# Partition sums of the mLSTM heads move from TensorE to GpSimd, and the low parts of the mixed rows from GpSimd to VectorE

## The chip, the cores and the metric

The kernel runs as one launch on the 8 cores of one Trainium2 chip. Each core has its own TensorE (matmuls into PSUM), VectorE, ScalarE, GpSimd and a queue on SyncE that issues most of the transfers. Each engine works through its own list of instructions in order and waits on semaphores for the others. The metric is the device time of the slowest core in microseconds.

## The reference, cut to what matters

The model is one step of a hybrid decoder trunk with D = 1024: a mixer (short gated convolution beside four mLSTM heads of 128 columns), cross-attention to a memory of 256 rows, and a SwiGLU feed-forward layer, with a residual around each. The prompt has 2048 tokens; there are 8 decode rows beside it. The change is in the mLSTM heads:

```python
w = einsum('bhld,bhsd->bhls', q, k) * exp(dmat - m_row[..., None])
g = exp(inter - m_row)
num = g[..., None] * einsum('bhvd,bhld->bhlv', C, q) + einsum('bhls,bhsv->bhlv', w, v)
den = g * einsum('bhd,bhld->bhl', n, q) + sum(w, axis=-1)
h = num / maximum(abs(den), exp(-m_row))[..., None]
...
h = h * rsqrt(mean(h * h, axis=-1, keepdims=True) + EPS)
y_ml = sigmoid(o) * (h * g_mh)
out = concatenate([y_conv, y_ml], axis=-1) @ w_out
```

Two of these operations are sums over the 128 columns of a head: the denominator `den` and the mean of `h * h`.

## The kernel before

Each core owns 256 prompt tokens and one decode row. Activations lie transposed, with features on the 128 partitions and 257 or 258 columns (256 tokens, the decode row, a pad). Matmuls are in float32r with both operands split into a high and a low part, three products for each: ScalarE makes the high part of a weight piece (`high`, `w_hi`), VectorE the low part (`low`, `w_lo`), each 128x1024, through rings of four slots. A slot of the raw ring `w_raw` is loaded again by SyncE when its `w_lo` is done.

The program first accumulates the state of the 7 blocks that stand before the own tokens (`kv_tile`), then projects the own tokens, and from about 229 to 312 us of the span works through the four heads (`for h in range(HEADS)` on each engine). After that come the output projection (`out`), the queries (`xq`), cross-attention, `xo`, the feed-forward layer and the final norm. The order on each engine is written out by hand.

In a head, TensorE runs: the projection `o`; `head_scores` (turned keys and values into `b6`, broadcast rows into `b5`, scores into `b4`); the projections `gc`, `hc`, `gb`; `head_mix`; two key tiles of the memory (`mk`); and `head_squares`. `head_mix` makes the numerators in `b7`, then sums `den` over the partitions with a matmul by a matrix of ones into `b5` (L807), then makes the state's update in `b6`. `head_squares` sums the squares of `hh` in the same way into `b4` (L815). Both are float32 matmuls, each of which runs as two.

On VectorE a head runs: the sigmoid of `o` (L1614, L1616); the exponents (L1620); `w_lo` for a later unit; the weights `wmat` (L1627) up to `den` (L1638, L1641, semaphore `vs_done`); `w_lo`; the convolution with `w_lo` in between, up to `mixed` (L1661, L1662); then, after the absolute values of `den` (`abs_done`), the maximum, the reciprocal and the product with the numerators, `hh` (L1668, L1670, L1672); `w_lo`; the new state (L1677); a key tile (L1599) and `w_lo`; then, after `hr_done`, the normalised head into `mixed` (L1606, L1608), the second key tile and `w_lo`.

On ScalarE: `head_exps` (L1162 to L1175), the taking of `gc`, weight splits, the absolute values of the summed `den` into `rden` (L1197, `abs_done`), the high part of `mixed` (`act_high`, L1179), the square of `hh` (L1200, `hsq_done`), and `head_norm`: the logarithm and the exponential of the summed squares (L1183, L1185, `hr_done`).

GpSimd makes in the heads only the eight low parts of the mixed rows, `act_low` (L507). Ahead of them stand the squares of the own rows (45 to 57 us), behind them `final_columns` and `residual_squares("out")` (L488, L491, L493), which square and add up the tiles of the residual for the next norm, then `key_lows` and the low parts of the queries (L542). The transfers of the decode caches, 1 MB each, are issued when the last head's update is done and share the DMA engines with the weight pieces of the out stage.

Of the kernel before, what the change touches and what calls it, by code (L numbers as in the profile page):

```python
# [20 lines left out]
P = 128  # L21
# [118 lines left out]
def trunk(nc, x_pre, x_tok, x_own, mem_x, mem_tok, w_kv, w_st, wg_d, cst_d, mats_d, sel_d, kvb_d, st_conv, st_c, st_n, st_m, kc_d, vc_d,  # L140
          y, o_fin, o_mk, o_mv):
    with ExitStack() as ctx:
# [3 lines left out]
        def sems(names):  # L146
            return [ctx.enter_context(nc.semaphore(n)) for n in names.split()]
# [30 lines left out]
        with ExitStack() as one:  # L178
# [6 lines left out]
            with ExitStack() as heads:  # L185
                k_tok = tensor(heads, "k_tok", [P, TT, P])
                v_tok = tensor(heads, "v_tok", [P, TT, V1])
                vs_tok = tensor(heads, "vs_tok", [P, TT, V1])
                emat = tensor(heads, "emat", [P, 3, P])
                wmat = tensor(heads, "wmat", [P, 3, P])  # L190
                qg = tensor(heads, "qg", [P, OWN])
                g_bc = tensor(heads, "g_bc", [P, OWN])
                e_bc = tensor(heads, "e_bc", [P, W])
                den = tensor(heads, "den", [P, W])
                rden = tensor(heads, "rden", [P, W])
                hh = tensor(heads, "hh", [P, W])
                gcb = tensor(heads, "gcb", [P, WH])
                yc = tensor(heads, "yc", [P, WH])
# [52 lines left out]
        def cut(n):  # L251
# [55 lines left out]
        turned, tok_copied, rows_bc, scored, em_done, e_done, ge_done, weighed, vs_done = sems(  # L307
            "turned tok_copied rows_bc scored em_done e_done ge_done weighed vs_done")
        num_done, upd_done, abs_done, hh_done, hsq_done, hss_done, hr_done, new_state = sems(
            "num_done upd_done abs_done hh_done hsq_done hss_done hr_done new_state")  # L310
# [166 lines left out]
        def _(pool):  # L477
# [26 lines left out]

            def act_low(k, n):
                pool.wait_ge(act_hi_done, n)
                pool.tensor_tensor(act_lo[:, k, :], mixed[:, k, :], act_hi[:, k, :].bitcast(F32), ALU.subtract).then_inc(act_lo_done, 1)  # L507

            for h in range(HEADS):
                act_low(h, 2 * h + 1)  # L510
                act_low(HEADS + h, 2 * h + 2)

# [42 lines left out]
        def _(pe):  # L555
# [238 lines left out]
            def head_mix(h):  # L794
# [10 lines left out]
                pe.matmul(b7[:, P:OWN], v_tok[:, 1, 0:P], w1, start=False, stop=True)  # L805
                pe.matmul(b7[:, DEC:DEC + 1], c_dec[:, h, :], qf[:, h, DEC:DEC + 1], start=True, stop=True)
                pe.matmul(b5[:, 0:OWN + 1], ones, den[:, 0:OWN + 1], start=True, stop=True).then_inc(num_done, 1)  # L807
                for i in range(TT):
                    mm = pe.matmul(b6[:, 0:V1], k_tok[:, i, :], vs_tok[:, i, :], start=i == 0, stop=i == TT - 1)
                mm.then_inc(upd_done, 1)  # L810

            def head_squares(h):
                pe.wait_ge(hsq_done, h + 1)
                pe.wait_ge(weighed, h + 1)
                pe.matmul(b4[:, 0:OWN + 1], ones, rden[:, 0:OWN + 1], start=True, stop=True).then_inc(hss_done, 1)  # L815

            for h in range(HEADS):
                if h:
                    gemm(AT["o", h])
                head_scores(h)  # L820
                gemm(AT["gc", h])
                gemm(AT["hc", h])
                gemm(AT["gb", h])
                head_mix(h)
                gemm(AT["mk", 2 * h])
                gemm(AT["mk", 2 * h + 1])
                head_squares(h)

# [138 lines left out]
        def _(act):  # L967
# [213 lines left out]
            def head_norm(h):  # L1181
                act.wait_ge(hss_done, h + 1)
                st(act.activation(rden[:, 0:OWN + 1], b4[:, 0:OWN + 1], ACT.Ln, scale=1.0 / P, bias=col(C_EPS)))  # L1183
                st.settle()
                act.activation(rden[:, 0:OWN + 1], rden[:, 0:OWN + 1], ACT.Exp, scale=-0.5).then_inc(hr_done, 1)  # L1185

            for h in range(HEADS):
# [7 lines left out]
                highs(AT["gb", h])  # L1195
                act.wait_ge(num_done, h + 1)
                act.activation(rden[:, 0:OWN + 1], b5[:, 0:OWN + 1], ACT.Abs).then_inc(abs_done, 1)  # L1197
                act_high(h, mixed_c, 2 * h + 2)
# [118 lines left out]
        def _(v):  # L1317
# [277 lines left out]
            def mem_keys(m):  # L1595
# [4 lines left out]
                lows_at("mk", m)  # L1600

            def head_memory(h):

# [6 lines left out]
            for h in range(HEADS):  # L1610
# [13 lines left out]
                v.wait_ge(scored, h + 1)  # L1624
                after(v, num_done, h)
                after(v, upd_done, h)
                v.tensor_tensor(wmat[:].rearrange("p i l -> p (i l)"), b4[:, 0:3 * P], emat[:].rearrange("p i l -> p (i l)"), ALU.mult).then_inc(weighed, 1)  # L1627
# [12 lines left out]
                st.settle()  # L1640
                v.tensor_tensor(den[:, P:OWN], den[:, P:OWN], wmat[:, 2, :], ALU.add).then_inc(vs_done, 1)  # L1641
                lows_at("gc", h)

# [13 lines left out]
                for j in (1, 2):  # L1657
# [8 lines left out]

                v.wait_ge(abs_done, h + 1)
                st(v.tensor_tensor(rden[:, 0:OWN + 1], rden[:, 0:OWN + 1], e_bc[:, 0:OWN + 1], ALU.max))  # L1668
                st.settle()
# [7 lines left out]
                v.scalar_tensor_tensor(out=state[:, h, :], in0=state[:, h, :], scalar=g_bc[:, OWN - 1:OWN], in1=b6[:, 0:V1],  # L1677
                                       op0=ALU.mult, op1=ALU.add).then_inc(new_state, 1)
                mem_keys(2 * h)
                head_memory(h)  # L1680
                mem_keys(2 * h + 1)

            def residual(kind, m):
# [284 lines left out]
```

## Time and profile before

| what | value |
|---|---|
| time of the kernel, median of 3 runs | 624.75 us (624.73 to 625.37) |
| the profiled run | 625.65 us |
| span of its slowest core (core 0) | 623.8 us |
| spans of the eight cores | 621.0 to 623.8 us |
| TensorE busy | 612.1 us, 98% of the span |
| VectorE busy | 380.0 us, 61% |
| ScalarE busy | 279.8 us, 45% |
| GpSimd busy | 145.3 us, 23% |
| granted clock of TensorE, mean of core 0 | 0.997 of 2.4 GHz |

The span is counted from the first to the last instruction of a core in one profiled execution; the profiled run's time is a little longer than its span. All rows below are from core 0, the slowest. In them PE is TensorE, PEld its weight loads, DVE VectorE, ACT ScalarE, POOL GpSimd; L807 is line 807 of the kernel, and a tile is named as in the program. `side` stands for the PSUM banks `b4` to `b7`, `gb` for the four banks of the large matmuls.

### The profile page before, as it was taken

What the parts mean: (1) busy time and instruction counts of PE and PEld (TensorE: products, weight loads), DVE (VectorE), ACT (ScalarE), POOL (GpSimd) and SP (SyncE); (2) the same over time, 40 slices, a digit from 0 to 9 for tenths busy, and PEclk for the clock granted to TensorE, in tenths of its full rate; (3) what the DMA queues carried; (4) which work ended last, traced back from release to release, by engine and by line L of the source; (5) the groups of instructions that cost most, each with busy time, mean ns of one, the idle gap of its engine ahead of it and who ended that gap; (6) DMA issues with size and microseconds to landing.
All of it is one profiled execution on the core that took longest, in us unless ns stands there. A gap on an engine that the chain in (4) does not pass through costs nothing.

```text
span 623.8 us, 11281 instructions; the slowest of 8 cores (621.0 to 623.8 us)
## 1 busy us (share of the span) xinstructions
PE 612.1 (98%) x4571; PEld 599.3 (96%) x4571; DVE 380.0 (61%) x707; ACT 279.8 (45%) x491; POOL 145.3 (23%) x140
## 2 busy tenths in 40 slices
PE   8999999999999999999999999999999999999995
PEld 7999999999999999999999988899999999999994
DVE  3756663553677239988867876476555555555552
ACT  4654251240635225564446554455645545454441
POOL 1006000000000000000067710073543443442331
PEclk9999999999999999999999999999999999999998
DMA  7997354413002114534488754275655555566632
GB/s 230 268 324 250 102 152 152 136 48 88 1 2 73 64 18 128 177 136 144 134 266 268 226 152 133 75 238 163 229 173 183 190 172 195 174 201 202 204 106 68
DMA packets 26804, 97.36 MB, mean 156 GB/s; under 512 B 3836, under 2 KB 4476, under 8 KB 25216
## 3 DMA queue, kind: packets, MB, share of 16 engines
q1 hardware_dynamic: 26320, 96.05, 49.2%
q8 instruction: 36, 0.59, 0.4%
q10 hardware_dynamic: 432, 0.59, 0.3%
q14 instruction: 16, 0.13, 0.1%
HBM read 92.93 MB, written 3.69 MB: 155 GB/s over the span
## 4 chain that ended last, share of the span: by engine, by line
PE 90%; POOL 3%; DMA 3%; DVE 1%; ACT 1%; issue 0%; SPq 0%; DVEq 0%; POOLq 0%
PE gb L558 56%; PE gb L570 8%; PE gb L571 7%; PE gb L572 7%; PE side L601 2%; DMA w_raw<-w_st 2%; POOL mk_lo L524 2%; PE side L901 1%; PE gb L630 1%; PE side L558 1%; DMA w_raw<-w_kv 1%; POOL r_tmp L493 1%; PE side L630 0%; PE side L570 0%; PE side L571 0%; PE side L572 0%
## 5 line engine op out<-in xcount | busy, mean ns | idle before, releaser
L992 ACT ACTIVATE w_hi<-w_raw 128x1024 fp32r<-128x1024 f32 x129 | 135.9, 1056 | 96.8 <-PE gb L558 88.6
L1329 DVE TENSOR_TENSOR w_lo<-w_raw,w_hi 128x1024 fp32r<-128x1024 f32 x128 | 165.8, 1302 | 14.4 <-ACT w_hi L992 14.0
L558 PE MATMUL gb<-xn_hi,w_hi 128*128 128x258 f32 (+1 forms) x584 | 166.2, 285 | 0.0
L558 PE MATMUL gb<-xn_lo,w_hi 128*128 128x258 f32 (+1 forms) x584 | 164.1, 282 | 0.0
L558 PE MATMUL gb<-xn_hi,w_lo 128*128 128x258 f32 (+1 forms) x576 | 163.6, 284 | 0.0
L558 PEld LDWEIGHTS gb<-xn_lo,w_hi 128*128 128x128 f32 x584 | 110.2, 189 | 0.1
L558 PEld LDWEIGHTS gb<-xn_hi,w_hi 128*128 128x128 f32 x584 | 109.8, 188 | 0.2
L558 PEld LDWEIGHTS gb<-xn_hi,w_lo 128*128 128x128 f32 x576 | 108.4, 188 | 0.0
L570 PE MATMUL gb<-wkv_hi,xp_hi 128*128 128x352 f32 (+1 forms) x300 | 98.7, 329 | 0.0
L571 PE MATMUL gb<-wkv_hi,xp_lo 128*128 128x352 f32 (+1 forms) x300 | 96.1, 320 | 0.0
L572 PE MATMUL gb<-wkv_lo,xp_hi 128*128 128x352 f32 (+1 forms) x300 | 95.5, 318 | 0.0
L507 POOL TENSOR_TENSOR act_lo<-mixed,act_hi 128x258 fp32r<-128x258 f32 x8 | 6.8, 849 | 252.2 <-ACT act_hi L1179 252.2
L1015 ACT ACTIVATE xp_hi<-x_raw,cst 128x256 fp32r<-128x256 f32 x64 | 29.4, 502 | 65.4 <-PE gb L572 60.8
L570 PEld LDWEIGHTS gb<-wkv_hi,xp_hi 128*128 128x128 f32 x300 | 56.5, 188 | 0.6
L571 PEld LDWEIGHTS gb<-wkv_hi,xp_lo 128*128 128x128 f32 x300 | 56.5, 188 | 0.0
L572 PEld LDWEIGHTS gb<-wkv_lo,xp_hi 128*128 128x128 f32 x300 | 56.4, 188 | 0.0
L548 POOL TENSOR_TENSOR hid<-gate,up 128x258 f32<-128x258 f32 x22 | 35.9, 1633 | 63.7 <-DVE up L1816 55.2
L558 PE MATMUL gb<-h_hi,w_hi 128*128 128x258 f32 x176 | 49.7, 283 | 0.0
L558 PE MATMUL gb<-h_hi,w_lo 128*128 128x258 f32 x176 | 49.7, 282 | 0.0
L558 PE MATMUL gb<-h_lo,w_hi 128*128 128x258 f32 x176 | 49.6, 282 | 0.0
L558 PE MATMUL gb<-act_hi,w_hi 128*128 128x258 f32 x128 | 36.7, 287 | 0.6 <-DVE w_lo L1329 0.6
L558 PE MATMUL gb<-act_hi,w_lo 128*128 128x258 f32 x128 | 36.0, 281 | 0.0
(297 smaller groups left out, 1125.5 us busy)
## 6 DMA issues: line engine op xcount, KB each, us to landing
w_raw<-w_st SPq DMA_DIRECT2D x129, 512.0 KB, 4.0
x_raw<-x_pre SPq DMA_DIRECT2D x13, 512.0 KB, 9.9
tok<-x_tok SPq DMA_DIRECT2D x6, 1024.0 KB, 14.4
w_raw<-w_kv SPq DMA_DIRECT2D x7, 512.0 KB, 8.5
x<-x_own SPq DMA_DIRECT2D x1, 1040.0 KB, 15.8
tok<-x_tok SPq DMA_DIRECT2D x2, 512.0 KB, 11.6
tok<-mem_tok SPq DMA_DIRECT2D x1, 1024.0 KB, 7.0
x_raw<-mem_x SPq DMA_DIRECT2D x2, 512.0 KB, 7.8
```

Source lines behind the costliest of these rows:

```text
L493: ins = pool.tensor_tensor(dst, dst, sq[:, 0:n], ALU.add)
L507: pool.tensor_tensor(act_lo[:, k, :], mixed[:, k, :], act_hi[:, k, :].bitcast(F32), ALU.subtract).then_inc(act_lo_done, 1)
L524: pool.tensor_tensor(mk_lo[:, m, :], mem_k[:, m, :], mk_hi[:, m, :].bitcast(F32), ALU.subtract).then_inc(mk_lo_done, 1)
L548: pool.tensor_tensor(hid[:, f % 2, :], gate[:, f % 2, :], up[:, f % 2, :], ALU.mult).then_inc(hid_done, 1)
L558: mm = pe.matmul(out, a, b, start=first and i == 0, stop=last and i == len(pairs) - 1)
L570: pe.matmul(bank[:, 0:c1 - c0], hi, wkv_hi[:, k, c0:c1], start=k == 0, stop=False)
L571: pe.matmul(bank[:, 0:c1 - c0], lo, wkv_hi[:, k, c0:c1], start=False, stop=False)
L572: mm = pe.matmul(bank[:, 0:c2 - c0], hi, wkv_lo[:, k, c0:c2], start=False, stop=k == KT - 1)
L601: mm = pe.matmul(st_banks[h // 2][:, h % 2 * V1:h % 2 * V1 + V1], kvp[:, b % 2, t, h * P:(h + 1) * P], sv[:, t, h, :], start=t == 0, stop= ...
L992: act.activation(w_hi[:, r % NS, :], w_raw[:, i % NR, :], ACT.Copy).then_inc(w_hi_done, 1)
L1015: act.activation(xp_hi[:, slot_x(i), :], x_raw[:, j % XH, k % 4, :], ACT.Copy, scale=col(gain + k)).then_inc(xp_hi_done, 1)
L1329: v.tensor_tensor(w_lo[:, r % NS, :], w_raw[:, i % NR, :], w_hi[:, r % NS, :].bitcast(F32), ALU.subtract).then_inc(w_lo_done, 1)
```

## The change

GpSimd sums `den` over the partitions with `partition_all_reduce` into a new tile `den_sum`, after `vs_done`, and the squares in `rden` into `sq_sum`, after `hsq_done`. Every partition receives the sum, as with the matrix of ones. ScalarE reads these tiles in place of the PSUM banks. The two matmuls are gone (`head_squares` altogether), and `num_done` now comes with the last matmul of the numerators; VectorE waits for it itself. VectorE makes the eight low parts of the mixed rows: the low part of a head's normalised rows in the next head, behind its `den`, that of the convolution's rows behind the new state, and the last one behind the last key tile.

```diff
--- before.py
+++ after.py
@@ -193,6 +193,8 @@
                 e_bc = tensor(heads, "e_bc", [P, W])
                 den = tensor(heads, "den", [P, W])
                 rden = tensor(heads, "rden", [P, W])
+                den_sum = tensor(heads, "den_sum", [P, W])
+                sq_sum = tensor(heads, "sq_sum", [P, W])
                 hh = tensor(heads, "hh", [P, W])
                 gcb = tensor(heads, "gcb", [P, WH])
                 yc = tensor(heads, "yc", [P, WH])
@@ -306,6 +308,7 @@
         cols_done, cols_copied, diag_ready, vbc_done, dec_ready = sems("cols_done cols_copied diag_ready vbc_done dec_ready")
         turned, tok_copied, rows_bc, scored, em_done, e_done, ge_done, weighed, vs_done = sems(
             "turned tok_copied rows_bc scored em_done e_done ge_done weighed vs_done")
+        den_done, = sems("den_done")
         num_done, upd_done, abs_done, hh_done, hsq_done, hss_done, hr_done, new_state = sems(
             "num_done upd_done abs_done hh_done hsq_done hss_done hr_done new_state")
         mixed_c, mixed_m, act_hi_done, act_lo_done = sems("mixed_c mixed_m act_hi_done act_lo_done")
@@ -502,13 +505,13 @@
             for m in range(KT):
                 add_square(m, x[:, m, :], row_acc[:, 0:WH], WH)
 
-            def act_low(k, n):
-                pool.wait_ge(act_hi_done, n)
-                pool.tensor_tensor(act_lo[:, k, :], mixed[:, k, :], act_hi[:, k, :].bitcast(F32), ALU.subtract).then_inc(act_lo_done, 1)
-
             for h in range(HEADS):
-                act_low(h, 2 * h + 1)
-                act_low(HEADS + h, 2 * h + 2)
+                pool.wait_ge(vs_done, h + 1)
+                after(pool, abs_done, h)
+                pool.partition_all_reduce(den_sum[:, 0:OWN + 1], den[:, 0:OWN + 1], P, bass.bass_isa.ReduceOp.add).then_inc(den_done, 1)
+                pool.wait_ge(hsq_done, h + 1)
+                after(pool, hr_done, h)
+                pool.partition_all_reduce(sq_sum[:, 0:OWN + 1], rden[:, 0:OWN + 1], P, bass.bass_isa.ReduceOp.add).then_inc(hss_done, 1)
 
             def residual_squares(kind, tiles=KT):
                 for m in range(tiles):
@@ -803,16 +806,10 @@
                 pe.matmul(b7[:, 0:OWN], state[:, h, 0:P], qg[:], start=True, stop=False)
                 pe.matmul(b7[:, 0:OWN], v_tok[:, 0, 0:P], w01, start=False, stop=False)
                 pe.matmul(b7[:, P:OWN], v_tok[:, 1, 0:P], w1, start=False, stop=True)
-                pe.matmul(b7[:, DEC:DEC + 1], c_dec[:, h, :], qf[:, h, DEC:DEC + 1], start=True, stop=True)
-                pe.matmul(b5[:, 0:OWN + 1], ones, den[:, 0:OWN + 1], start=True, stop=True).then_inc(num_done, 1)
+                pe.matmul(b7[:, DEC:DEC + 1], c_dec[:, h, :], qf[:, h, DEC:DEC + 1], start=True, stop=True).then_inc(num_done, 1)
                 for i in range(TT):
                     mm = pe.matmul(b6[:, 0:V1], k_tok[:, i, :], vs_tok[:, i, :], start=i == 0, stop=i == TT - 1)
                 mm.then_inc(upd_done, 1)
-
-            def head_squares(h):
-                pe.wait_ge(hsq_done, h + 1)
-                pe.wait_ge(weighed, h + 1)
-                pe.matmul(b4[:, 0:OWN + 1], ones, rden[:, 0:OWN + 1], start=True, stop=True).then_inc(hss_done, 1)
 
             for h in range(HEADS):
                 if h:
@@ -824,7 +821,6 @@
                 head_mix(h)
                 gemm(AT["mk", 2 * h])
                 gemm(AT["mk", 2 * h + 1])
-                head_squares(h)
 
             def mem_values(ks):
 
@@ -1180,7 +1176,7 @@
 
             def head_norm(h):
                 act.wait_ge(hss_done, h + 1)
-                st(act.activation(rden[:, 0:OWN + 1], b4[:, 0:OWN + 1], ACT.Ln, scale=1.0 / P, bias=col(C_EPS)))
+                st(act.activation(rden[:, 0:OWN + 1], sq_sum[:, 0:OWN + 1], ACT.Ln, scale=1.0 / P, bias=col(C_EPS)))
                 st.settle()
                 act.activation(rden[:, 0:OWN + 1], rden[:, 0:OWN + 1], ACT.Exp, scale=-0.5).then_inc(hr_done, 1)
 
@@ -1193,8 +1189,8 @@
                 take("gc", h, gcb[:], bias=col(C_BGC + h))
                 highs(AT["hc", h])
                 highs(AT["gb", h])
-                act.wait_ge(num_done, h + 1)
-                act.activation(rden[:, 0:OWN + 1], b5[:, 0:OWN + 1], ACT.Abs).then_inc(abs_done, 1)
+                act.wait_ge(den_done, h + 1)
+                act.activation(rden[:, 0:OWN + 1], den_sum[:, 0:OWN + 1], ACT.Abs).then_inc(abs_done, 1)
                 act_high(h, mixed_c, 2 * h + 2)
                 act.wait_ge(hh_done, h + 1)
                 act.activation(rden[:, 0:OWN + 1], hh[:, 0:OWN + 1], ACT.Square).then_inc(hsq_done, 1)
@@ -1599,6 +1595,10 @@
                 v.tensor_tensor(mem_k[:, m, :], ps, r_row[:, 0:NMEM], ALU.mult).then_inc(evac_v, 1)
                 lows_at("mk", m)
 
+            def act_low(k, n):
+                v.wait_ge(act_hi_done, n)
+                v.tensor_tensor(act_lo[:, k, :], mixed[:, k, :], act_hi[:, k, :].bitcast(F32), ALU.subtract).then_inc(act_lo_done, 1)
+
             def head_memory(h):
 
                 sig = mixed[:, HEADS + h, 0:OWN + 1]
@@ -1623,6 +1623,7 @@
                 v.wait_ge(e_done, 3 * h + 3)
                 v.wait_ge(scored, h + 1)
                 after(v, num_done, h)
+                after(v, den_done, h)
                 after(v, upd_done, h)
                 v.tensor_tensor(wmat[:].rearrange("p i l -> p (i l)"), b4[:, 0:3 * P], emat[:].rearrange("p i l -> p (i l)"), ALU.mult).then_inc(weighed, 1)
                 v.wait_ge(tok_copied, 2 * h + 2)
@@ -1639,6 +1640,8 @@
                                           op0=ALU.mult, op1=ALU.add))
                 st.settle()
                 v.tensor_tensor(den[:, P:OWN], den[:, P:OWN], wmat[:, 2, :], ALU.add).then_inc(vs_done, 1)
+                if h:
+                    act_low(HEADS + h - 1, 2 * h)
                 lows_at("gc", h)
 
                 ps = unit("hc", h)
@@ -1665,6 +1668,7 @@
                 v.sem_inc(evac_v, 1)
 
                 v.wait_ge(abs_done, h + 1)
+                v.wait_ge(num_done, h + 1)
                 st(v.tensor_tensor(rden[:, 0:OWN + 1], rden[:, 0:OWN + 1], e_bc[:, 0:OWN + 1], ALU.max))
                 st.settle()
                 st(v.reciprocal(rden[:, 0:OWN + 1], rden[:, 0:OWN + 1]))
@@ -1676,9 +1680,11 @@
                 v.wait_ge(num_done, h + 1)
                 v.scalar_tensor_tensor(out=state[:, h, :], in0=state[:, h, :], scalar=g_bc[:, OWN - 1:OWN], in1=b6[:, 0:V1],
                                        op0=ALU.mult, op1=ALU.add).then_inc(new_state, 1)
+                act_low(h, 2 * h + 1)
                 mem_keys(2 * h)
                 head_memory(h)
                 mem_keys(2 * h + 1)
+            act_low(KT - 1, 2 * HEADS)
 
             def residual(kind, m):
                 ps = unit(kind, m)
```

## Rows read from the trace of the kernel before

**Rows 1.** The first page of the profile: busy time, and the chain by engine.

```profile
PE 612.1 (98%) x4571; PEld 599.3 (96%) x4571; DVE 380.0 (61%) x707; ACT 279.8 (45%) x491; POOL 145.3 (23%) x140
...
PE 90%; POOL 3%; DMA 3%; DVE 1%; ACT 1%; issue 0%; SPq 0%; DVEq 0%; POOLq 0%
```

**Rows 2.** The chain of work in order of time: start us, us, what.

```profile
262.22 0.54 PE side L807 x2
...
268.90 0.43 PE side L815 x2
...
314.38 1.14 DVE w_lo L1329
...
315.54 11.97 DMA w_raw<-w_st
```

**Rows 3.** Waits, 225 to 400 us: us in total, times, longest us.

```profile
DVE hh L1606 <- ACT rden L1185: 4.9, 4, 1.6
...
DVE rden L1668 <- ACT rden L1197: 2.6, 3, 0.9
...
PE gb L558 <- DVE w_lo L1329: 0.6, 1, 0.6
PE side L558 <- POOL act_lo L542: 0.6, 1, 0.6
```

**Rows 4.** VectorE's timeline: start us, us, instruction, [idle before it].

```profile
232.04 0.29 DVE L1614 TENSOR_SCALAR mixed<-mixed 128x257 f32<-128x257 f32 x1
...
237.53 0.29 DVE L1641 TENSOR_TENSOR den<-den,wmat 128x128 f32<-128x128 f32 x1
...
242.81 0.21 DVE L1662 SCALAR_TENSOR_TENSOR mixed<-gb,cst,yc 128x1 f32<-128x1 f32 x1
...
256.86 0.29 DVE L1641 TENSOR_TENSOR den<-den,wmat 128x128 f32<-128x128 f32 x1
...
263.22 0.43 DVE L1668 TENSOR_TENSOR rden<-rden,e_bc 128x257 f32<-128x257 f32 x1 [0.87 <-ACT rden L1197]
...
265.48 0.43 DVE L1672 TENSOR_TENSOR hh<-side,rden 128x257 f32<-128x257 f32 x1
265.82 1.21 DVE L1329 TENSOR_TENSOR w_lo<-w_raw,w_hi 128x1024 fp32r<-128x1024 f32 x1
...
270.33 0.49 DVE L1606 SCALAR_TENSOR_TENSOR hh<-hh,cst,rden 128x257 f32<-128x257 f32 x1 [1.57 <-ACT rden L1185]
...
314.30 1.22 DVE L1329 TENSOR_TENSOR w_lo<-w_raw,w_hi 128x1024 fp32r<-128x1024 f32 x1
...
319.75 1.63 DVE L1329 TENSOR_TENSOR w_lo<-w_raw,w_hi 128x1024 fp32r<-128x1024 f32 x1
```

**Rows 5.** ScalarE's timeline in head 1, the same columns.

```profile
262.80 0.39 ACT L1197 ACTIVATE rden<-side 128x257 f32<-128x257 f32 x1 [0.63 <-PE side L807]
263.08 0.41 ACT L1179 ACTIVATE act_hi<-mixed 128x258 fp32r<-128x258 f32 x1
265.94 0.42 ACT L1200 ACTIVATE rden<-hh 128x257 f32<-128x257 f32 x1 [2.45 <-DVE hh L1672]
...
269.37 0.48 ACT L1183 ACTIVATE rden<-side,cst 128x257 f32<-128x257 f32 x1 [2.06 <-PE side L815]
```

**Rows 6.** GpSimd's timeline, the same columns.

```profile
243.56 0.75 POOL L507 TENSOR_TENSOR act_lo<-mixed,act_hi 128x258 fp32r<-128x258 f32 x1 [186.45 <-ACT act_hi L1179]
...
263.57 0.75 POOL L507 TENSOR_TENSOR act_lo<-mixed,act_hi 128x258 fp32r<-128x258 f32 x1 [10.16 <-ACT act_hi L1179]
...
319.69 0.62 POOL L491 TENSOR_TENSOR sq<-x 128x258 f32<-128x258 f32 x1
...
322.83 1.61 POOL L493 TENSOR_TENSOR r_tmp<-r_tmp,sq 128x258 f32<-128x258 f32 x1
...
325.28 0.75 POOL L493 TENSOR_TENSOR r_tmp<-r_tmp,sq 128x258 f32<-128x258 f32 x1
330.26 0.79 POOL L491 TENSOR_TENSOR sq<-x 128x258 f32<-128x258 f32 x1 [4.24 <-DVE x L1685]
```

## The prediction

> **What bounds the kernel now.** I read the first page of the profile first. TensorE is busy for 98% of the span and carries 90% of the chain that ended last; GpSimd has 3% of it [rows 1]. Work taken off TensorE is therefore worth its time wherever TensorE really is what ends last, and the question is whether it is in the stage that changes. That stage is the four heads, from about 229 to 312 us.
>
> So next the chain of work in order of time. In head 1 the doubled matmul that sums the denominators (L807) takes 0.54 us of it and the one that sums the squares (L815) 0.43 us; the same pair stands in each of the four heads [rows 2]. These two are what the change takes off TensorE: 4 x (0.54 + 0.43) = 3.9 us. In the heads TensorE has no gap, so at first sight the change is worth 3.9 us. But the same chain leaves TensorE where the last head ends: it goes over ScalarE and VectorE to the weight split `w_lo` at 314.4 us, which frees the slot that the next weight piece is loaded into; that transfer takes 11.97 us [rows 2]. Then TensorE waits 0.6 us for a `w_lo`, and a little later 0.6 us for GpSimd's `act_lo` [rows 3]. Between 225 and 400 us its matmuls wait for nothing else that long. So the end is set by two things that are level within 0.6 us: TensorE's queue, and the moment at which VectorE ends that `w_lo`. A gain has to come on both; a loss needs only one.
>
> Third, VectorE's own timeline [rows 4]. From its first instruction of head 0 (232.04) to the end of that `w_lo` (314.30 + 1.22 = 315.52) it takes 83.5 us. Its idle time in there is two waits: 4.9 us in four waits for `hr_done` (the normalisation of the head, L1185) and 2.6 us in three waits for the denominators' absolute values (L1197) [rows 3]. The rest, 83.5 - 4.9 - 2.6 = 76.0 us, is work in order. VectorE is nearly as full as TensorE here, and it is an in-order queue with both sums in its loop. That is why the time of one GpSimd sum, which I call R, decides.
>
> **The change part by part.** *Taken off TensorE:* 3.9 us, as above. The largest possible gain.
>
> *Moved to VectorE:* eight `act_low` subtractions of 128x258. The nearest row is the product L1672, 128x257, whose follower starts 0.34 us later [rows 4]; the widest price near it is the row's own 0.43. Seven of them lie before the `w_lo` that counts (the eighth follows it): 7 x 0.34 = 2.4 us, so VectorE's work becomes 78.4 us. On GpSimd they cost the path nothing: an `act_low` took 0.75 us there after a wait of 10 us [rows 6].
>
> *The squares' sum on GpSimd.* The chain that VectorE waits for starts with `hh` (L1672) at 265.48. ScalarE's square starts 0.46 later and takes 0.42; the step from ScalarE to GpSimd is 0.07 (263.08 + 0.41 to 263.57); then R; 0.04 back; the logarithm and the exponential with their gaps take 270.33 - 269.37 = 0.96 [rows 4, 5, 6]. Together R + 1.95 us. VectorE fills it with `w_lo`, the new state, a key tile and another `w_lo`, from 265.48 to its idle at 270.33 - 1.57 = 268.76, which is 3.28 us, and now 0.34 of `act_low`: 3.62. So it idles R - 1.67 us per head, where TensorE's queue now makes it idle 4.9 us in four. Below R = 1.67 this wait is gone.
>
> *The denominators' sum on GpSimd.* `den` is ready at 256.86 + 0.29 = 257.15 and VectorE is ready to use the result at 263.22 - 0.87 = 262.35 (0.34 later with the new `act_low`): 5.54 us. In it go 0.07, R, 0.04, the absolute value's 0.39 and 0.03. There is no wait as long as R is under 5.0 us; in head 0, from 237.82 to 243.02 without the extra instruction, under 4.7. The 2.6 us idle of now go, as TensorE's numerators no longer have L807 behind them. A late sum also holds ScalarE's queue (`act_high`, then the square and the weight splits behind it), all of which VectorE needs only after that same wait, so nothing is counted twice.
>
> *The sum for VectorE:* 78.4 + 4 x (R - 1.67) = 71.7 + 4R us, against 83.5 now. Level at R = 2.95 us. Shorter, and the stage gains 4 us per microsecond until TensorE's 3.9 is used up at R = 2.0; longer, and it loses 4 us per microsecond, and past 5.0 another 4, as the denominators are late too.
>
> *R itself.* No row of before has GpSimd sum over partitions, so I bound it. Below: it must at least read and write 257 columns twice over, once to sum and once to give every partition the result; the cheapest pass over 258 columns took 0.62 us, so 1.24. Above: 128 partitions are seven halvings, and a pass beside a busy VectorE took 1.61 us [rows 6]: 11.3. I take seven passes at the cheapest price, 7 x 0.62 = 4.3 us, an estimate: it is nearer to the low rows since the sum has one operand and not two. With it: 71.7 + 17.2 = 88.9, which is +5.4 us.
>
> The Trainium skill (GPSIMD Engine Reference, section Cross-partition — where GPSIMD wins) has a measured reduction along the partitions at 247,699 ns for 2048 columns. No run here shows it; at 121 ns a column 257 columns would take 31 us, an estimate from that page, and the sum would be some +218 us.
>
> *Contention.* `w_lo` took 1.22 us in the heads and 1.63 beside GpSimd's squares and additions, of two and three streams [rows 4, 6], so 0.41 is what a shared stretch costs. In the squares' window VectorE waits anyway. In the denominators' window one `w_lo` per head meets a sum of two streams over 4 us: two thirds of 0.41, four times, 1.1 us (bounds 0 and, two splits at full price, 3.3).
>
> *GpSimd's own queue.* The waits behind which its sums stand hold nobody else back: no `act_low` is left there, and the squares of the next stage come after the heads in any case. They have 4.24 us of slack before the tile at 330.26 [rows 6]; a longer delay would go to TensorE's second 0.6 us wait. I take nothing for it.
>
> Total +5.4 + 1.1 = +6.5 us. The profiled run took 625.65 us with a span of 623.8; the median of the three runs is 624.75, 0.9 lower, and I add the change to that: **631.3 us**. About 0.2%, 1.25 us, is what a measurement of this kernel can tell from no change.
>
> **The rivals.**
>
> *The sum is short, and TensorE's gain is realised (faster).* For: GpSimd is idle in the heads, one pass is 0.62 us, and both sums had slack in front of them (3.0 us from square to logarithm, 266.36 to 269.37). Against: it needs R under 2.3, less than four cheap passes. Price: at R = 2.0 or less -3.9 + 1.1 = -2.8 us, 622.0; without contention 620.9. Decides below R = 2.34 (-1.25 us). Chance 0.17.
>
> *It cancels.* R from 2.34 to 2.97: within 1.25 us of 624.75. Chance 0.10.
>
> *The sum is long, and both sums are on VectorE's path (slower still).* Past 5.0 us the absolute value is late too. At R = 8: 71.7 + 32 = 103.7, +20.2; 3 x 3.0 + 3.3 = 12.3 of idle before the maximum; contention 2: +34.5, 659. At 11.3: 686, and from there 8 us for each microsecond more. For: an addition of GpSimd beside a busy VectorE took 1.61 us instead of 0.75 [rows 6]. Against: the stretch of either sum holds few of VectorE's large operations. Chance 0.20 for 6 us and more, of which 0.05 for beyond the bound of 11.3.
> By the section of the Trainium skill named above, with its 31 us, this rival would give 843 us.
>
> *Changing GpSimd's kind of work costs time.* The first sum after ordinary operations, and the first ordinary operation after the last sum (the squares of the out tiles), might each start late by some S. No row shows it; a bound from rows is 0 and the slowest transfer of that stretch, 11.97 us [rows 2]. The first can hide in GpSimd's 186 us of idle time [rows 6] unless it comes after the wait for `den`; then it costs S + 4.3 - 4.7. The second costs S - 4.24. At S = 12 that is 11.6 + 7.7, 651; at S under 4.24 nothing. Chance 0.13, 632 to 651.
> The Trainium skill (GPSIMD Engine Reference, section Instruction dispatch) tells of loadable code whose first call pays about 6 us that no profiled instruction shows; by that the second place would cost 1.7 us and the first, if exposed, 5.6.
>
> *My forecast,* R from 3 to 6 with nothing else: 0.40, its own range 626 to 643.
>
> **How the numbers follow.** Faster is the short sum, 0.17. Same is the cancelling, 0.10. Slower is the rest: 0.40 + 0.20 + 0.13 = 0.73. The range runs from the short sum's 621 to R = 8, 660; what lies outside is the tail of the long sum and a little of the short one, under 0.2.
>
> **What would show it.** L807 and L815 gone and TensorE's heads 3.9 us shorter in busy time; two sums per head on GpSimd with about 4.3 us each (the step that I trust least); VectorE idle ahead of the gain of `hh` (L1606) for R - 1.7, about 2.6 us in each head, for ScalarE and behind it GpSimd, and not at all ahead of the maximum (L1668); TensorE idle about 2 us per head, waiting for `w_lo`; the `w_lo` after the last key tile some 5 to 7 us later. It is wrong if R is outside 3 to 6, if GpSimd starts late at a change of work, or if VectorE's own rows grow beside GpSimd by more than the 1.1 us.

## The result, and the profile after

The changed kernel took 631.33 us (median of 5 runs, 629.17 to 645.89) against 625.24 for the kernel before (624.73 to 626.04) in the same sitting; the ratio is 1.0085, interval [1.0073, 1.0098]. The ratio leaves out the run of 645.89, in which the clock of two cores was held down. By the medians the change makes the kernel slower by 6.1 us, by the ratio 5.3; 631.3 was predicted. The number is right; the way to it is not, and most of what follows is about that.

The page, first the busy times, then the chain by engine, to be held against [rows 1]:

```profile
PE 610.7 (97%) x4555; PEld 598.1 (95%) x4555; DVE 389.8 (62%) x715; ACT 279.1 (44%) x491; POOL 155.6 (25%) x140
...
PE 47%; POOL 4%; DVE 2%; issue 1%; ACT 0%; DVEq 0%; POOLq 0%
```

Sixteen matmuls are gone, GpSimd works 10.3 us more, VectorE 9.8. The shares of this chain add up to only 54%, because it could be followed back to 279 us and no further; they can't be set against the 90% of before. GpSimd's timeline after, against [rows 6] (start us, us, instruction, [idle before it]):

```profile
237.62 2.71 POOL L511 PARTITION_ALL_REDUCE den_sum<-den  x1 [183.82 <-DVE den L1642]
...
257.88 1.94 POOL L511 PARTITION_ALL_REDUCE den_sum<-den  x1 [9.25 <-DVE den L1642]
267.70 2.28 POOL L514 PARTITION_ALL_REDUCE sq_sum<-rden  x1 [7.89 <-ACT rden L1196]
...
314.54 0.17 POOL L537 COPY fin<-small 4x1 f32<-4x1 f32 x1
328.61 0.61 POOL L491 TENSOR_TENSOR r_tmp<-x 128x258 f32<-128x258 f32 x1 [13.89 <-issue]
```

Two things are to be seen. A sum over the partitions takes 1.9 to 2.3 us (the first 2.71), half of the 4.3 that I had taken. And behind the last copy GpSimd stands for 13.89 us in which it waits for nothing that the profile shows ("issue"); its input `x` has long been there. In the kernel before this product began 1.39 us after the same copy, when `x` came:

```profile
318.01 1.53 POOL L488 TENSOR_TENSOR r_tmp<-x 128x258 f32<-128x258 f32 x1 [1.39 <-DVE x L1685]
```

I call the 13.89 us the stand. On the eight cores it is 11.1 to 13.9 us long, and on each of them the chain that ended last runs through its end.

VectorE after, against [rows 4], the same columns:

```profile
237.40 1.22 DVE L1325 TENSOR_TENSOR w_lo<-w_raw,w_hi 128x1024 fp32r<-128x1024 f32 x1
...
258.04 2.15 DVE L1325 TENSOR_TENSOR w_lo<-w_raw,w_hi 128x1024 fp32r<-128x1024 f32 x1
...
264.47 0.43 DVE L1672 TENSOR_TENSOR rden<-rden,e_bc 128x257 f32<-128x257 f32 x1 [0.21 <-DVE mixed L1665]
...
267.07 1.22 DVE L1325 TENSOR_TENSOR w_lo<-w_raw,w_hi 128x1024 fp32r<-128x1024 f32 x1
...
268.46 1.09 DVE L1600 TENSOR_TENSOR act_lo<-mixed,act_hi 128x258 fp32r<-128x258 f32 x1
...
315.27 1.22 DVE L1325 TENSOR_TENSOR w_lo<-w_raw,w_hi 128x1024 fp32r<-128x1024 f32 x1
316.41 0.42 DVE L1600 TENSOR_TENSOR act_lo<-mixed,act_hi 128x258 fp32r<-128x258 f32 x1
```

No wait of [rows 3] is left on VectorE in the heads except 0.2 to 0.6 us behind its own `mixed`. In their place its own instructions are longer: the `w_lo` beside the denominators' sum takes 2.15 us instead of 1.22, the `act_lo` beside the squares' sum 1.09 instead of the 0.42 that the last one takes alone. From head 0 (231.70) to the end of the `w_lo` behind the last key tile (316.49) it is 84.8 us, against 83.5 before on the same core, which was the shortest stretch of the eight then (83.5 to 84.4); from head 0 to the last key tile, over all cores, 83.25 against 82.55 in the mean. So the heads are longer by 0.7 us.

ScalarE after, against [rows 5]:

```profile
267.19 0.42 ACT L1196 ACTIVATE rden<-hh 128x257 f32<-128x257 f32 x1 [2.48 <-DVE hh L1676]
...
270.02 0.51 ACT L1179 ACTIVATE rden<-sq_sum,cst 128x257 f32<-128x257 f32 x1 [1.46 <-POOL sq_sum L514]
```

From the square to the logarithm it was 3.43 us (265.94 to 269.37) and is 2.83. TensorE's matmuls wait more, against [rows 3] (us in total, times, longest):

```profile
PE gb L561 <- DVE w_lo L1325: 3.1, 3, 2.0
...
PE side L610 <- POOL r_tmp L496: 1.1, 1, 1.1
PE side L561 <- POOL act_lo L545: 1.0, 1, 1.0
```

And the chain in order of time, where [rows 2] had a transfer behind the heads (start us, us, what):

```profile
311.45 12.15 PE gb L561 x96
323.59 0.02 issue
323.62 0.43 DVE x L1691
324.05 4.55 issue
328.61 0.62 POOL r_tmp L491
...
344.73 8.55 POOL mk_lo L527 x8
353.28 2.59 POOL act_lo L545 x2
355.87 0.04 issue
355.91 1.68 PE side L561 x12
```

The chain now runs from the stand over GpSimd's squares and low parts to the first scores of the cross-attention, which start at 355.91. In the kernel before:

```profile
351.50 1.68 PE side L558 x12
```

That is 4.4 of the 5.7 us by which the span grew; the last 1.2 is the store of `y` landing later. TensorE, which has waited, also runs at a lower granted clock for a while (stretch and length, busy time of PE, PEld, DVE, ACT and POOL, then the granted clock, the DMA share, GB/s):

```profile
326.00:330.00 4.00, 3.29 (x28) 3.08 (x26) 0.09 (x1) 1.18 (x2) 1.23 (x2) 1.00 1.00 342
330.00:334.00 4.00, 2.72 (x14) 2.75 (x15) 4.00 (x6) 3.58 (x6) 3.72 (x3) 0.70 1.01 360
334.00:338.00 4.00, 4.00 (x31) 4.00 (x31) 4.00 (x5) 2.87 (x4) 3.56 (x5) 0.87 0.87 237
```

In the kernel before it was 1.00 from 330 to 338 us. 1.00 is 2.4 GHz; 0.70 and 0.87 are means of stretches that lie partly at the lower level, 1.2 GHz, and they follow TensorE's idle time at about 330 us. Length times shortfall, 4 x 0.30 + 4 x 0.13, is at most 1.7 us of work at the full clock, an estimate, as TensorE stood still for a part of the first stretch.

### The profile page after: what moved, and what is told of

Its sections match the earlier page's. It is cut to its first block, busy times and chain, and to the rows that moved or that the text cites. A ratio compares the mean times of both kernels' runs of the same rounds, so it can differ in the third digit from the quotient of the medians.

```text
span 629.5 us, 11267 instructions; the slowest of 8 cores (622.6 to 629.5 us)
## 1 busy us (share of the span) xinstructions
PE 610.7 (97%) x4555; PEld 598.1 (95%) x4555; DVE 389.8 (62%) x715; ACT 279.1 (44%) x491; POOL 155.6 (25%) x140
## 4 chain that ended last, share of the span: by engine, by line
PE 47%; POOL 4%; DVE 2%; issue 1%; ACT 0%; DVEq 0%; POOLq 0%
PE gb L561 44%; POOL r_tmp L496 2%; POOL mk_lo L527 1%; PE side L897 1%; PE side L561 1%; DVE w_lo L1325 1%; POOL sq L494 1%; POOL act_lo L545 0%; DVE gained L1832 0%; PE side L877 0%; DVE rden L1674 0%; PE side L868 0%; PE side L909 0%; DVE yc L1661 0%; DVE x L1691 0%
## 5 line engine op out<-in xcount | busy, mean ns | idle before, releaser
L1325 DVE TENSOR_TENSOR w_lo<-w_raw,w_hi 128x1024 fp32r<-128x1024 f32 x128 | 168.5, 1323 | 16.0 <-ACT w_hi L988 15.6
L511 POOL PARTITION_ALL_REDUCE den_sum<-den x4 | 8.5, 2132 | 211.6 <-DVE den L1642 211.6
```

The source lines that it names most:

```text
L511: pool.partition_all_reduce(den_sum[:, 0:OWN + 1], den[:, 0:OWN + 1], P, bass.bass_isa.ReduceOp.add).then_inc(den_done, 1)
L1325: v.tensor_tensor(w_lo[:, r % NS, :], w_raw[:, i % NR, :], w_hi[:, r % NS, :].bitcast(F32), ALU.subtract).then_inc(w_lo_done, 1)
```

## The experiments

All medians below are against the kernel before in the same sitting (624.7 to 625.2 us), with the interval of the ratio.

**The low parts alone.** The eight `act_low` go to VectorE, the sums stay on TensorE.

```diff
-                pool.tensor_tensor(act_lo[:, k, :], mixed[:, k, :], act_hi[:, k, :].bitcast(F32), ALU.subtract).then_inc(act_lo_done, 1)
...
+                v.tensor_tensor(act_lo[:, k, :], mixed[:, k, :], act_hi[:, k, :].bitcast(F32), ALU.subtract).then_inc(act_lo_done, 1)
```

> Only the second half of the change: VectorE makes the eight low parts, both sums stay matmuls on TensorE. Theory A (the loss is GpSimd's change of work behind the last sum, about 14 us in the changed kernel, and VectorE's operations that stand still beside a sum, about 5.7 us in all, against TensorE's 3.9): neither is here, and VectorE has 2.4 us of idle time per head for 2 x 0.34 us, so no change, 624.5 to 626 us. Theory B (the moved low parts themselves load VectorE, which is nearly full): 7 x 0.34 = 2.4 us and more, 627 or above.

625.51 us, 1.0003 [0.9994, 1.0012]: no change. Eight instructions of 0.42 us on VectorE cost nothing measurable, and on core 4, the slowest here, VectorE's two waits of [rows 3] are 4.4 and 1.6 us, against 5.8 and 2.6 on the same core of the kernel before: the 2.4 us between them are the seven low parts. The theory that the moved low parts cost the time fell.

**The change of work alone.** The kernel above, and one sum of one column on GpSimd behind the heads, of a constant.

```diff
+            pool.wait_ge(hss_done, HEADS)
+            pool.partition_all_reduce(den_sum[:, 0:1], ident[:, 0:1], P, ...)
             final_columns()
             residual_squares("out")
```

> The kernel of e1 (sums on TensorE, low parts on VectorE) with one all-reduce of a single column, its result used by nobody, on GpSimd behind the squares of the last head, so that GpSimd changes its work there and back as in the changed kernel, with no sum beside VectorE in the heads. Theory A: the first square of the out tiles starts at about 328 us, 10 us late, of which 4.2 us are slack: 4 to 5 us over e1, 629 to 630.5. The rival, that the wait for weight transfers in this stage hides the restart: as e1, 624.5 to 626.

628.82 us, 1.0061 [1.0048, 1.0074], which is 3.3 us above the low parts alone. GpSimd's timeline:

```profile
311.40 0.40 POOL L530 PARTITION_ALL_REDUCE den_sum<-mats  x1 [257.36 <-PE side L810]
...
312.07 0.17 POOL L527 COPY fin<-small 4x1 f32<-4x1 f32 x1
326.21 0.61 POOL L489 TENSOR_TENSOR r_tmp<-x 128x258 f32<-128x258 f32 x1 [13.97 <-issue]
```

The sum took 0.40 us; the first product behind it stood for 13.97. Copies in between did not. So the stand belongs to the step from a sum over the partitions to an elementwise product, whatever the length of the sum, and by itself costs about 3.3 us in this place. With the low parts alone, where GpSimd has been idle as long, there is no stand.

The Trainium skill (GPSIMD Engine Reference, section Instruction dispatch) says that the first call of freshly loaded code pays a load of some 6 us that no profiled instruction shows. The trace agrees that nothing profiled fills the stand; its length differs, 7.0 to 14.2 us over the runs here. That the stand is such a load no run here shows.

**The stand moved into the heads.** The changed kernel, with the last head's squares on TensorE and one product of one column behind the last sum, so that GpSimd stands while nobody needs it.

```diff
+                if h < HEADS - 1:
                     pool.wait_ge(hsq_done, h + 1)
                     after(pool, hr_done, h)
                     pool.partition_all_reduce(sq_sum[:, 0:OWN + 1], rden[:, 0:OWN + 1], P, ...).then_inc(hss_done, 1)
+                if h == HEADS - 1:
...
+                    pool.tensor_tensor(den_sum[:, W - 1:W], ident[:, 0:1], ident[:, 0:1], ALU.mult)
```

> The changed kernel, but the squares of the last head are summed on TensorE as before, and a one-column multiplication on GpSimd behind the last head's denominators makes it change its work there, at about 302.5 us. Theory A: the 14 us of the change end by 317 us, GpSimd's first square of the out tiles starts at about 318 us as before and not at 328.6, and of the 6 us lost some 3 to 4.5 come back: 626.5 to 628.5. My forecast (the length of a sum in VectorE's loop sets the loss): three of four heads keep both sums, so 630 to 631.

626.56 us, 1.0026 [1.0014, 1.0038]: 4.8 of the 6.1 us come back (3.7 of 5.3 by the ratios). The slowest core, core 3:

```profile
300.47 1.94 POOL L511 PARTITION_ALL_REDUCE den_sum<-den  x1 [9.26 <-DVE den L1653]
309.79 0.18 POOL L518 TENSOR_TENSOR den_sum<-mats 128x1 f32<-128x1 f32 x1 [7.38 <-issue]
...
317.61 1.53 POOL L491 TENSOR_TENSOR r_tmp<-x 128x258 f32<-128x258 f32 x1 [6.12 <-DVE x L1702]
```

The stand is shorter here, 7.2 to 8.6 us over the cores, and the first square again waits only for its input. What is left is 1.4 us of loss although TensorE does 3.5 us less. It does not lie in the heads: from head 0 to the last key tile it is 82.5 us in the mean, as before (82.55). On the three slowest cores, 3, 4 and 7, TensorE waits 1.9 to 2.1 us behind the heads for a `w_lo` whose weight piece came late; core 3:

```profile
PE gb L565 <- DVE w_lo L1336: 1.9, 1, 1.9
...
ACT w_hi L999 <- DMA w_raw<-w_st: 6.4, 1, 6.4
```

**One sum at a time.** The denominators alone on GpSimd, and the squares of heads 0 to 2 alone (with the last head's squares on TensorE and the early product).

```diff
-                pool.partition_all_reduce(sq_sum[:, 0:OWN + 1], rden[:, 0:OWN + 1], P, ...)
+                pe.matmul(b4[:, 0:OWN + 1], ones, rden[:, 0:OWN + 1], start=True, stop=True)
...
-                pool.partition_all_reduce(den_sum[:, 0:OWN + 1], den[:, 0:OWN + 1], P, ...)
+                pe.matmul(b5[:, 0:OWN + 1], ones, den[:, 0:OWN + 1], start=True, stop=True)
```

> Only the denominators are summed on GpSimd; the squares stay on TensorE; VectorE makes the low parts. GpSimd's last sum is then that of the last head's denominators and its change of work starts at about 304.5 us, behind the four copies. Theory A: the change of work is over by about 318.5 us, TensorE has 4 x 0.54 = 2.2 us less, and VectorE's stalls of 0.9 us in three heads and 0.34 x 2 of low parts fit into its 2.4 us of idle time per head: 622.5 to 624. A rival, that any sum on GpSimd costs VectorE more than TensorE gains: 625 to 628.

> The complement of the denominators alone: GpSimd sums the squares of heads 0 to 2, the denominators and the last head's squares are summed on TensorE, and a product of one column behind the third sum lets GpSimd reload early; nothing is left out. Theory A (the squares' sum has a path of 2.4 us from the square to the logarithm that fits below VectorE's work, but makes the mixed rows' low parts 1.09 us in place of 0.42): 625 to 626.5 us, no gain, as against 624.5 with the denominators alone; w_lo at 1.21 everywhere, act_lo at 1.09 in three heads. Rival (the stall beside a sum costs nothing, and each sum that leaves TensorE gains): 623.5 to 624.5 us.

Denominators alone: 624.47 us, 0.999 [0.9982, 0.9999]. Squares alone: 623.74, 0.9982 [0.9973, 0.9991], where no gain was expected: that miss shows that a stalled `act_lo` costs nothing where VectorE has a longer wait to lose. The reason is in VectorE's time from one head to the next (from the first instruction of the sigmoid, L1614 in the kernel before, heads 1 to 3, over the cores):

| kernel | us per head | VectorE waits in a head | stalled beside a sum |
|---|---|---|---|
| before | 21.3 to 21.4 | 1.5 to 1.6 and 0.9 | none |
| denominators alone | 20.6 to 21.0 | 0.2 to 0.6 | `w_lo` 2.15 |
| squares alone | 20.4 to 20.9 | 0.2 to 0.6, in the last head also 1.0 to 1.2 | `act_lo` 1.09 |
| both (the change) | 21.35 | 0.2 to 0.6 | both |

With one sum moved each head gets shorter, with both VectorE is full and the head is as long as before.

**The squares summed twice.** The kernel with the stand in the heads, and in heads 0 to 2 a second sum that nothing reads, ahead of the real one: the prediction's 4 us per microsecond of sum, put to the test.

```diff
+                    pool.partition_all_reduce(sq_two[:, 0:OWN + 1], rden[:, 0:OWN + 1], P, ...)
                     pool.partition_all_reduce(sq_sum[:, 0:OWN + 1], rden[:, 0:OWN + 1], P, ...)
```

> The changed kernel with the last head's squares on TensorE and the early reload (626.6 us), and the squares of heads 0 to 2 summed twice, the first sum into a tile that nothing reads. Theory A (the squares' sum lies on VectorE's path as soon as it is over some 2.9 us: the prediction's level): the logarithm starts 2.3 us later, VectorE waits 1.7 to 2.3 us ahead of the normed head, three times, and the time is 5 to 7 us more, 631.5 to 633.5 us. Rival (the chain has slack, TensorE's queue of pieces covers it): 626.5 to 629 us.

634.91 us, 1.0166 [1.0152, 1.018]: 8.35 us above the kernel that it was made from, more than expected. VectorE's waits and one of them:

```profile
DVE hh L1619 <- ACT rden L1194: 8.2, 3, 2.7
```

```profile
277.48 0.49 DVE L1619 SCALAR_TENSOR_TENSOR hh<-hh,cst,rden 128x257 f32<-128x257 f32 x1 [2.73 <-ACT rden L1194]
```

The second sum ends 2.7 us after the first; the head grows from 21.35 to 24.07, by 2.7, three times. A sum of 2.28 us thus just fills the time that VectorE has for it, and each microsecond above lies on the path in full. The prediction had put the sum at which this wait begins at 1.67; it lies at 2.3, as the `act_lo` beside the sum is 0.67 longer. (The 2.9 us of the expectation is another figure of the prediction, the 2.95 at which VectorE's whole stretch is as long as before.)

**The caches' transfers.** The changed kernel with both sample caches (2 MB) fetched behind the piece of tile 4 of the query projection, issued at 332 us instead of 315; and, as a control, the kernel before with the second cache alone moved there.

```diff
                 if (kind, m) == ("out", 5):
...
                     sp.wait_ge(vs_done, HEADS)
+                if (kind, m) == ("xq", 4):
                     sp.dma_start(k_cache[:], kc_d).then_inc(cache_loaded, 16)
                     sp.dma_start(v_cache[:], vc_d).then_inc(cache_loaded, 16)
```

> The changed kernel with both sample caches (2 MB) fetched behind the piece of tile 4 of the query projection instead of at the end of the heads; nothing is left out. Theory A (GpSimd's stand before its first product after the sums is long, 11 to 14 us, because it falls beside the caches' transfers; 7.4 us where they don't run): the stand shrinks to 8 to 10.5 us on all cores and the time falls to 627 to 629.5 us. Rival (its length doesn't come from the transfers): 11 to 14 us as before, 630 to 631.5 us.

> The kernel before with the later v_cache alone; nothing is left out. Theory A (what the late pieces cost is only seen once the heads are shorter): within 0.2% of the kernel before, 624 to 625.5 us. Rival (the 2 MB of caches holds the kernel before too): 621 to 623 us.

The changed kernel with late caches: 624.87 us, 0.9995 [0.9986, 1.0004]. The whole loss is gone, more than either theory had it. Core 0:

```profile
314.40 0.17 POOL L538 COPY fin<-small 4x1 f32<-4x1 f32 x1
322.59 0.61 POOL L492 TENSOR_TENSOR r_tmp<-x 128x258 f32<-128x258 f32 x1 [8.01 <-issue]
```

The stand is 8.0 to 8.6 us on all cores instead of 11.1 to 13.9: beside the caches' transfers it is longer, core by core by 2.5 to 5.9 us. And ScalarE's wait for a weight piece after the heads (312 to 345 us) falls from the first of these rows, of the changed kernel, to the second:

```profile
ACT w_hi L988 <- DMA w_raw<-w_st: 6.5, 1, 6.5
```

```profile
ACT w_hi L989 <- DMA w_raw<-w_st: 0.6, 1, 0.6
```

TensorE then waits for nothing over 0.3 us on this core between 312 and 360 us. The control: 624.98 us, 1.0002 [0.9993, 1.0011]. In the kernel before, moving the second cache gains nothing, though ScalarE waited 6.0 us for pieces there: TensorE, with more to do, waited 0.6 us. The late pieces cost time once GpSimd is late, as here, or the heads are shorter, as in the next runs.

**Towards the better version.** Each single sum with the second cache late; the denominators so, with the `w_lo` of `gc` made ahead of `den` instead of beside its sum; and both sums (the last head's squares on TensorE) with both caches late, that order and the early product.

```diff
+                lows_at("gc", h)
                 st.settle()
                 st(v.scalar_tensor_tensor(out=den[:, 0:OWN], in0=qg[:], ...
...
-                lows_at("gc", h)
```

> Only the denominators on GpSimd (squares on TensorE), and the second sample cache (v_cache, 1 MB) is fetched behind the piece of tile 4 of the query projection instead of right behind the first cache; nothing is left out. Theory A (the denominators' sum gains 2 to 4 us in the heads on every core, but the pieces of the output projection queue behind 2 MB of caches on half of the cores, spans 618 to 622): with 1 MB less ahead of them all cores reach the faster ones, 620 to 622 us. Rival (the cores differ for another cause, or another transfer takes the cache's place in the queue): 624 to 625 us, as with the denominators alone.

> The squares of heads 0 to 2 alone on GpSimd (denominators and the last head's squares on TensorE, early reload) with the second cache fetched behind tile 4 of the query projection; nothing is left out. Theory A (the two gains add: 1.0 us from the heads, 1.6 us from the late pieces, as with the denominators): 621.8 to 622.8 us. Rival (the squares alone already had their pieces in time, spans 618.6 to 621.9): no gain, 623.3 to 624 us.

> The denominators alone on GpSimd with the later v_cache, and w_lo of the tile gc made ahead of the denominators instead of behind them, out of the sum's time; nothing is left out. Theory A (an operation of VectorE with two inputs in SBUF waits 0.7 to 0.9 us while a sum runs, and that sets the head's period of 20.9 us): that w_lo takes 1.21 and the period falls to 20.0 to 20.6 us, 620 to 622 us. Rival (what comes into the sum's time in its place, the product of hc and its w_lo, is stalled as much, or TensorE sets the period by now): 622.3 to 623.5 us.

> Both sums on GpSimd (the last head's squares on TensorE and a product of one column behind the last sum, so that GpSimd reloads within the heads), both sample caches fetched behind tile 4 of the query projection, and w_lo of the tile gc made ahead of the denominators; nothing is left out. Theory A (with the reload and the transfers out of the way what is left is VectorE's head of 21.35 us, of which 0.7 is the stalled w_lo): head period 20.5 to 20.8 us, 621 to 622.7 us, at or below the denominators alone (622.7 to 622.9). Rival (the other stalls or TensorE's tiles keep the period at 20.9 to 21.4): 623 to 625 us.

Denominators with the late cache: 622.89 us, 0.9974 [0.9964, 0.9985], a microsecond above what was expected, but with spans of 619.3 to 620.6 on all cores where they were 618.3 to 622.5: the slow cores gained. Squares: 622.98, 0.9967 [0.9954, 0.9979]; what differs from the squares without it is within the intervals. The denominators with `w_lo` first: 622.66, 0.9963 [0.9951, 0.9975], no more than without it. That `w_lo` is back at 1.22, the next one, still partly in the sum's time, takes 1.45, and a new wait has come for the 0.7 us saved. The first sum of the program, which now starts with no `w_lo` under way, takes 1.85 us and not 2.71 (core 2):

```profile
237.93 1.85 POOL L512 PARTITION_ALL_REDUCE den_sum<-den  x1 [182.54 <-DVE den L1647]
...
255.53 1.22 DVE L1329 TENSOR_TENSOR w_lo<-w_raw,w_hi 128x1024 fp32r<-128x1024 f32 x1
...
258.42 1.45 DVE L1329 TENSOR_TENSOR w_lo<-w_raw,w_hi 128x1024 fp32r<-128x1024 f32 x1
...
269.27 0.49 DVE L1610 SCALAR_TENSOR_TENSOR hh<-hh,cst,rden 128x257 f32<-128x257 f32 x1 [1.09 <-ACT rden L1185]
```

That last wait is for the squares on TensorE. With both sums on GpSimd it does not come: 622.07 us, 0.996 [0.9945, 0.9974], a head takes 20.44 us on every core and head 0 to the last key tile 79.9 us (82.55 before). It is the fastest median, 2.7 us below the kernel before, but its interval overlaps those of the three others.

## Why the prediction was right in its number and where it was not

**TensorE loses 3.9 us of work: held.** The eight pairs of matmuls are gone (4571 to 4555). What it was worth is seen where VectorE, the stand and the weight pieces leave room: 2.7 us in the last experiment, which takes 3.5 us off TensorE.

**R, one sum, 4.3 us: failed.** It is 1.94 and 2.28 (2.71 the first). Seven passes at the price of the cheapest was a guess from rows of another operation; the lower bound of 1.24 was much nearer. The Trainium skill (GPSIMD Engine Reference, section Cross-partition — where GPSIMD wins) has 247,699 ns for a `tensor_reduce` along the partitions of 2048 columns. It does not fit this operation: an estimate from it gives 31 us for 257 columns, and 1.94 to 2.71 were measured.

**71.7 + 4R for VectorE: the slope held, the constant was short.** With R = 2.28 it gives 80.8, and 84.8 was measured. The doubled squares confirm the slope for the squares' sum, 2.7 us in each of three heads for 2.7 us of sum. With that R alone the rival of the short sum would have come true: 80.8 is 2.7 under the 83.5 of before.

**Contention, 1.1 us: mis-sized.** `w_lo` beside the denominators' sum was 0.93 longer in three heads and 0.23 in head 0, 3.0 us; I had named 3.3 as the upper bound and taken a third, from the 0.41 of a `w_lo` beside elementwise products [rows 4]. The `act_lo` stalls by 0.67 in each head, but there VectorE would have waited R - 1.67 = 0.6 us in any case, as the prediction had it for the squares' window; so they add up to next to nothing. 80.8 + 3.0 = 83.8; the waits ahead of the maximum, for which the sum had nothing, are 0.21 us three times and 0.58, together 1.2, and with them it is 85.0, within 0.2 of the 84.8. In these rows the one that starts later is the longer: the `w_lo` at 237.40, ahead of the sum at 237.62, keeps its 1.22, and that sum takes 2.71 in place of 1.85 to 1.94; the `w_lo` at 258.04, behind the sum at 257.88, takes 2.15. The Trainium skill (GPSIMD Engine Reference, section Key points) says that GpSimd shares its interfaces to SBUF with VectorE and that instructions of VectorE with two inputs in SBUF contend. The trace agrees: both stalled instructions are of that kind, and the new state (268.20, one input in PSUM) took its 0.34 beside the sum that stalled an `act_lo`.

**GpSimd's change of work, nothing: failed, and it is most of the loss.** The sum had 4.24 us of slack for it and no length; I had it as a rival with 0.13: the second place S - 4.24 for S up to 12, 632 to 651 us. The stand is 13.89 on core 0; the first square starts 10.6 us later than before, of which 4.24 go into the wait of [rows 6], about 2 into squares and low parts that run faster than before, and 4.4 arrive at the scores. By itself, in the second experiment, it costs 3.3. The first place, ahead of the first sum, was hidden as the prediction said: that sum starts 0.14 us after `den`. That it takes 0.77 more than the later ones is the `w_lo` that was under way, not a change of work: without it the first sum takes 1.85.

**The shares of the 6.1 us.** Low parts alone 0.3 (within the spread); the stand, by the experiment that hides it, 4.8, which takes in 0.7 of the heads, as the last head is shorter there. The 1.4 that are left go with the late weight pieces of the slowest cores; that is argued from their waits, not shown by a run of its own. The shares are not independent: with the caches' transfers away, all of it goes, although the heads stay at 83.2 us.

**What was to be seen.** VectorE's idle of 2.6 us ahead of the gain of `hh`, TensorE's 2 us per head and a `w_lo` 5 to 7 us late: none came. The `w_lo` was 1.0 us later (316.49 against 315.52), and TensorE waited 1.9 us in all of 229 to 312. No wait ahead of the maximum but 0.2 to 0.6 for VectorE's own `mixed`: held. So 631.3 came out as +5.4 for a sum that was too long by half, where a loss of a like size stood in a term set to nothing. The prediction named three signs of being wrong, R outside 3 to 6 us, a late start at a change of work and VectorE's rows longer by more than 1.1 us: all three came. The number within 0.1 us is chance; the mechanism that came was the rival of the change of work, whose own range began at 632.

**What stays open.** What GpSimd does in the stand, and why it grows beside transfers: no traffic of its own is told apart in the trace. The run with late caches shortens the stand and brings the weight pieces earlier at once, and which of the two gives back how much was not separated. The kernel before with both caches late was not run, only with one.

## What to carry to other kernels

Before GpSimd is given an operation of another kind, look where it has to go back to its usual one: that step lasted 7 to 14 us here, unseen in the busy times, and is free only if it falls into idle time that is longer. An engine that looks idle may still lengthen its neighbour's instructions, so a sum moved to it is priced by the stretch of both engines, not by its own length. And where a prediction comes out by the number, its own signs have to be looked up one by one in the trace all the same.

## What the runs showed of the hardware

A sum of 257 columns over 128 partitions, with the result on all of them, takes 1.85 us on GpSimd when no subtraction of VectorE from SBUF is under way at its start, 1.94 when an `act_lo` has 0.2 us left, 2.25 to 2.28 when a `w_lo` has 0.5 to 0.6 left, and 2.71 and 2.83 when one has 1.0 and 1.1 left; one of one column takes 0.40. The step from such sums to an elementwise product takes 7.0 to 9.2 us in the heads, 8.0 to 8.6 behind them without the caches' transfers and 11.1 to 14.2 beside these. Copies between them need no such time. A `w_lo` of VectorE that starts 0.16 us behind a sum takes 2.15 us instead of 1.22, one that starts before it (267.07, the sum from 267.70) 1.22. TensorE's clock was granted at 0.70 in the mean from 330 to 334 us, of which a wait of 2.0 us takes the first 1.3, and at 0.87 in the next 4 us, against 1.00 without the wait.
